# Transformer block chain on one core: weight tiles 256 bytes apart, shorter inverse-root steps, layer norm statistics by feature-wide products

**Profiler page.** The page is one execution under the profiler, slowest core; times in us unless marked ns, Lnnn a source line. Parts: engine busy times, 40 slices in busy tenths (PEclk is TensorE's granted clock), DMA queues, the critical chain, the costliest instruction groups (busy, mean ns, idle before and its releaser), DMA issues.

```text
span 1772.8 us, 23331 instructions
## 1 busy us (share of the span) xinstructions
PE 1750.4 (99%) x9576; PEld 1495.6 (84%) x9576; DVE 987.4 (56%) x1416; ACT 670.4 (38%) x940; POOL 1.9 (0%) x11
## 2 busy tenths in 40 slices
PE   9999999999999999999999999999999999999999
PEld 7788998888889988998888889888887888888787
DVE  4776753424247576753434347747677665356555
ACT  4555341313133566441313134435355232222332
POOL 0000000000000000000000000000000000000000
PEclk9999999999999999999999999999999999999999
DMA  6222322222222122223222222221222223322341
GB/s 218 96 92 93 126 96 95 95 95 95 95 96 97 71 72 72 75 76 112 90 101 95 95 95 96 72 72 68 76 84 72 95 95 118 119 95 95 118 143 72
DMA packets 28884, 169.73 MB, mean 96 GB/s; under 512 B 2880, under 2 KB 7680, under 8 KB 9728
## 3 DMA queue, kind: packets, MB, share of 16 engines
q1 hardware_dynamic: 22592, 156.44, 24.8%
q10 hardware_dynamic: 6208, 12.08, 2.0%
HBM read 166.39 MB, written 5.27 MB: 97 GB/s over the span
## 4 chain that ended last, share of the span: by engine, by line
PE 89%; DVE 5%; ACT 3%; issue 1%; DMA 1%; SPq 0%; DVEq 0%; ACTq 0%
PE ps L1759 28%; PE ps L1761 27%; PE ps L1760 27%; PE ps L1896 2%; DVE w_lo L952 1%; PE ps L1963 1%; ACT w_hi L443 1%; DMA stage<-slabs 1%; PE ps L1875 1%; PE ps L2133 0%; ACT y L611 0%; PE ps L2265 0%; ACT act_hi L616 0%; PE ps L2040 0%; PE ps L1830 0%
## 5 line engine op out<-in xcount | busy, mean ns | idle before, releaser
L1759 PE MATMUL ps<-act_hi,w_lo 128*128 128x512 f32 (+1 forms) x1512 | 547.0, 362 | 6.7 <-DVE act_lo L952 2.9
L1761 PE MATMUL ps<-act_lo,w_hi 128*128 128x512 f32 (+1 forms) x1512 | 539.7, 357 | 0.0
L1760 PE MATMUL ps<-act_hi,w_hi 128*128 128x512 f32 (+1 forms) x1512 | 539.6, 357 | 0.0
L443 ACT ACTIVATE w_hi<-stage 128x2048 fp32r<-128x2048 f32 (+4 forms) x147 | 268.2, 1824 | 386.0 <-PE ps L1761 385.4
L952 DVE TENSOR_TENSOR w_lo<-stage,w_hi 128x2048 fp32r<-128x2048 f32 (+6 forms) x152 | 323.4, 2128 | 88.3 <-ACT w_hi L443 81.0
L1759 PEld LDWEIGHTS ps<-act_hi,w_lo 128*128 128x128 f32 x1512 | 285.7, 189 | 53.7 <-issue 7.6
L1761 PEld LDWEIGHTS ps<-act_lo,w_hi 128*128 128x128 f32 x1512 | 285.5, 189 | 41.7
L1760 PEld LDWEIGHTS ps<-act_hi,w_hi 128*128 128x128 f32 x1512 | 285.4, 189 | 40.9 <-issue 1.0
L1759 PE MATMUL ps<-hid_hi,w_lo 128*128 128x512 f32 (+1 forms) x608 | 218.4, 359 | 2.1 <-DVE w_lo L952 2.1
L1761 PE MATMUL ps<-hid_lo,w_hi 128*128 128x512 f32 (+1 forms) x608 | 216.9, 357 | 0.0
L1760 PE MATMUL ps<-hid_hi,w_hi 128*128 128x512 f32 (+1 forms) x608 | 215.3, 354 | 0.0
(11 more groups left out here) (304 smaller groups left out, 2166.6 us busy)
## 6 DMA issues: line engine op xcount, KB each, us to landing
stage<-slabs SPq DMA_DIRECT2D x147, 1024.0 KB, 4.8
bias_rows<-bias_line ACTq DMA_DIRECT2D x1, 3072.0 KB, 13.8
strips<-dilated ACTq DMA_DIRECT2D x2, 1024.0 KB, 4.8
y<-x_t ACTq DMA_DIRECT2D x3, 512.0 KB, 9.0
out<-y ACTq DMA_DIRECT2D x3, 512.0 KB, 2.6
strips<-bias_rows ACTq DMA_DIRECT2D x1, 1024.0 KB, 5.8
strips<-bias_rows ACTq DMA_DIRECT2D x2, 512.0 KB, 3.7
stage<-slabs SPq DMA_DIRECT2D x3, 256.0 KB, 8.6
```

Of the source, the lines that this page charges most:

```text
L443: nc.scalar.activation(w_hi[p][:, 0:w], stage[s][:, 0:w], ACT.Copy).then_inc(cast_hi, 1)
L1759: mm(out, l_lo, r_hi, start=start, stop=False, skip_group_check=shared)
L1760: mm(out, l_hi, r_hi, start=False, stop=False, skip_group_check=shared)
L1761: return mm(out, l_hi, r_lo, start=False, stop=stop, skip_group_check=shared)
```

**Starting point.**

| | before |
|---|---|
| median of 3 runs | 1774.2 us (1772.81 to 1774.4) |
| profiled execution | 1774.56 us, span 1772.8 us |
| PE busy (matmul) | 1750.4 us (99%), 9576 instructions |
| PE weight loads busy | 1495.6 us (84%) |
| DVE busy | 987.4 us (56%) |
| ACT busy | 670.4 us (38%) |
| chain that ended last | PE 89%, DVE 5%, ACT 3%, issue 1%, DMA 1% |
| granted TensorE clock | 0.998 |
| DMA | 169.73 MB, mean 96 GB/s |
| matmuls 128x512 of the slab products, act, hid, h, o and c operands | 3 x (1048 + 416 + 176 + 80 + 52) |
| matmuls 128x256 of the slab products | 3 x (464 + 192 + 96 + 96) |

**Task.**

```python
def _layernorm(x, g, b):
    xf = x.astype(jnp.float32)
    mu = xf.mean(-1, keepdims=True)
    var = jnp.square(xf - mu).mean(-1, keepdims=True)
    return ((xf - mu) * lax.rsqrt(var + LN_EPS) * g + b).astype(x.dtype)

def rmsnorm(a, g):
    af = a.astype(jnp.float32)
    af = af * lax.rsqrt(jnp.mean(af * af, axis=-1, keepdims=True) + EPS)
    return (af * g.astype(jnp.float32)).astype(a.dtype)

# first block, DEPTH = 2, alpha = sqrt(2)
        x = _layernorm(alpha * x + y, ln_mix_g[l], ln_mix_b[l])
        x = _layernorm(alpha * x + _mlp(x, mlp_w_up[l], mlp_w_down[l]), ln_mlp_g[l], ln_mlp_b[l])
...
# second block
    h = rmsnorm(x, g_mix[i])
    z = h @ w_in[i]
    ...
    h = rmsnorm(x, g_ffn[i])
    gate = causal_dwconv3(h @ w_gate[i], ffn_conv_w[i], ffn_conv_b[i])
    x = x + (jax.nn.silu(gate) * (h @ w_up[i])) @ w_down[i]
    ple_gate = jax.nn.sigmoid(rmsnorm(x, g_ple[i]) @ w_ple_gate[i])
```

**Change tried.** The w_hi and w_lo tiles become 256 bytes longer, so each of them starts 256 bytes further along than the one before would have it, and slabs of the half-width products start 64 bytes into their tile. A few other tiles get padding or another order. The layer norms' squares are summed like the means, with one fp32 matmul of 256 columns per half against the matrix of 1/1024, and the inverse root is worked out for every partition, without token columns and without the spread. Tiles 4 to 7 are centred after the first two pairs are scaled. ScalarE squares the root (with half the scale inside), so the Newton step takes two products on VectorE where it took three. The sums of the mixed norm (g_mix) are asked for at step 6 of the slab before, and its spread at step 2 of the next. In the MLA part the cast of slab 4 and one rope step move behind two scalings.

```diff
...
@@ -92,6 +92,15 @@
     return 1 + max(n for n in range(g) if place(n) == place(g))
+APART = 256
+BY_HALVES = {f + k for f in AFTER_NORM for k in range(-3, 3)} | {DIL_A + 2, DIL_B + 2}
+def first_weight(g):
+    return 16 if g in BY_HALVES else 0
@@ -169,8 +178,8 @@
         stage = [keep(f"stage{s}", [P, SLAB]) for s in range(2)]
-        w_hi = [keep(f"w_hi{s}", [P, SLAB], F32R) for s in range(2)]
-        w_lo = [keep(f"w_lo{s}", [P, SLAB], F32R) for s in range(2)]
+        w_hi = [keep(f"w_hi{s}", [P, SLAB + APART // 4], F32R) for s in range(2)]
+        w_lo = [keep(f"w_lo{s}", [P, SLAB + APART // 4], F32R) for s in range(2)]
         act_hi = keep("act_hi", [P, KT, T], F32R)
@@ -194,7 +203,7 @@
         rden = keep("rden", [P, 4 * 16])
-        negsink = keep("negsink", [P, 16])
+        negsink = keep("negsink", [P, 16 + 48])
         ps = ctx.enter_context(nc.psum_tensor("ps", [P, 8, BANK], F32))
@@ -226,23 +235,24 @@
         strips, top_strips = part(top, ("strips", [P, SLAB], F32))
-        w_hi2, w_lo2, _ = part(top_strips, ("w_hi2", [P, SLAB], F32R), ("w_lo2", [P, SLAB], F32R))
+        w_hi2, w_lo2, _ = part(top_strips, ("w_hi2", [P, SLAB + APART // 4], F32R),
+                                ("w_lo2", [P, SLAB + 16], F32R))
         w_hi.append(w_hi2)
         w_lo.append(w_lo2)
         o_hi, o_lo, gap = part(0, ("o_hi", [P, KT, T], F32R), ("o_lo", [P, KT, T], F32R))
         swa_k_hi, swa_k_lo, _ = part(gap, ("swa_k_hi", [P, 2, T], F32R), ("swa_k_lo", [P, 2, T], F32R))
         dv_hi, dv_lo, top = part(gap, ("dv_hi", [P, 2, T], F32R), ("dv_lo", [P, 2, T], F32R))
         assert top <= top_strips - SLAB
-        (sq_hi, sq_lo, sv_hi, sv_lo, s_prob, s_pt_hi, s_pt_lo, _) = part(
-            top_strips, ("sq_hi", [P, 4, T], F32R), ("sq_lo", [P, 4, T], F32R), ("sv_hi", [P, 8, 3 * 64], F32R),
+        (sq_hi, sq_lo, _, sv_hi, sv_lo, s_prob, s_pt_hi, s_pt_lo, _) = part(
+            top_strips, ("sq_hi", [P, 4, T], F32R), ("sq_lo", [P, 4, T], F32R), ("apart", [P, APART // 4 + 16], F32), ("sv_hi", [P, 8, 3 * 64], F32R),
             ("sv_lo", [P, 8, 3 * 64], F32R), ("s_prob", [P, 2, BAND.total], F32), ("s_pt_hi", [P, BAND.total], F32R),
             ("s_pt_lo", [P, BAND.total], F32R))
         dq_hi, dq_lo, dk_hi, dk_lo, top = part(
             top_strips, ("dq_hi", [P, 2, T], F32R), ("dq_lo", [P, 2, T], F32R), ("dk_hi", [P, 2, T], F32R),
             ("dk_lo", [P, 2, T], F32R))
-        u_pad, d_prob, d_pt_hi, d_pt_lo, rstd2, _ = part(
-            top, ("u_pad", [P, 2, T + 2], F32), ("d_prob", [P, 2, CAUSAL.total], F32),
-            ("d_pt_hi", [P, CAUSAL.total], F32R), ("d_pt_lo", [P, CAUSAL.total], F32R), ("rstd2", [P, T], F32))
+        d_prob, d_pt_hi, d_pt_lo, rstd2, u_pad, _ = part(
+            top, ("d_prob", [P, 2, CAUSAL.total], F32), ("d_pt_hi", [P, CAUSAL.total], F32R),
+            ("d_pt_lo", [P, CAUSAL.total], F32R), ("rstd2", [P, T], F32), ("u_pad", [P, 2, T + 2], F32))
...
@@ -440,7 +452,8 @@
                     act.wait_ge(slab_done, place_free(g) + more)
-                nc.scalar.activation(w_hi[p][:, 0:w], stage[s][:, 0:w], ACT.Copy).then_inc(cast_hi, 1)
+                o = first_weight(g)
+                nc.scalar.activation(w_hi[p][:, o:o + w], stage[s][:, 0:w], ACT.Copy).then_inc(cast_hi, 1)
@@ -448,10 +461,19 @@
-            def wide_roots(name, dst, sums, scale):
+            def wide_roots(name, dst, square, sums, scale):
                 act.wait_ge(wide_sum, WIDE[name])
-                nc.scalar.activation(dst, sums, RSQRT, scale=float(scale), bias=eps[:, 1:2]).then_inc(wide_root, 1)
+                link(nc.scalar.activation(dst, sums, RSQRT, scale=float(scale), bias=eps[:, 1:2]))
+                nc.scalar.activation(square, dst, ACT.Square, scale=float((scale / 2) ** 0.5)).then_inc(wide_root, 1)
+            def half_roots(n, h):
+                act.wait_ge(mean_done, 2 * n + h + 1)
+                nc.scalar.activation(sum1[:, half_cols(h)], ps[:, 4 + 2 * h, 0:HALF], ACT.Square).then_inc(mean_squared, 1)
+                act.wait_ge(half_var, 2 * n + h + 1)
+                link(nc.scalar.activation(sum2[:, half_cols(h)], stat[:, half_cols(h)], RSQRT))
+                nc.scalar.activation(sum1[:, half_cols(h)], sum2[:, half_cols(h)], ACT.Square, scale=float(0.5 ** 0.5))                    .then_inc(half_root, 1)
@@ -516,7 +538,7 @@
                 cast(g + 2)
-            wide_roots("mla_q", sum1[:, :], ps[:, 4, :], D / Q_RANK)
+            wide_roots("mla_q", sum1[:, :], stat[:, :], ps[:, 4, :], D / Q_RANK)
             for t in range(3):
...
@@ -622,7 +644,7 @@
                     squares(0, j)
-                root(f"ln{n}a", 2, 0)
+                half_roots(n, 0)
                 cast(first + 4)
@@ -631,7 +653,7 @@
                 cast(first + 6)
-                root(f"ln{n}b", 2, 2)
+                half_roots(n, 1)
                 apply(1, range(4))
...
@@ -981,10 +1004,10 @@
                 dve.wait_ge(wide_root, WIDE[name])
-                link(nc.vector.scalar_tensor_tensor(dst, sums, float(RMS_EPS / scale), root, ALU.add, ALU.mult))
-                link(nc.vector.scalar_tensor_tensor(dst, dst, float(-0.5 * scale), root, ALU.mult, ALU.mult))
-                return nc.vector.scalar_tensor_tensor(dst, dst, 1.5, root, ALU.add, ALU.mult)
+                link(nc.vector.scalar_tensor_tensor(dst, sums, float(RMS_EPS / scale), dst, ALU.add, ALU.mult))
+                return nc.vector.scalar_tensor_tensor(dst, dst, 1.5, root, ALU.subtract, ALU.mult, reverse0=True)
@@ -1109,33 +1132,32 @@
-                def over_tiles(bank, tiles):
-                    return ps[:, bank, 0:HALF].unsqueeze(1).broadcast_to([P, tiles, HALF])
+                def over_tiles(part, tiles):
+                    return part.unsqueeze(1).broadcast_to([P, tiles, HALF])
+                def centre(h, t, tiles):
+                    c = half_cols(h)
+                    return nc.vector.tensor_tensor(y[:, t:t + tiles, c], y[:, t:t + tiles, c],
+                                                   over_tiles(ps[:, 4 + 2 * h, 0:HALF], tiles), ALU.subtract)
                 def statistics(h):
-                    c, at, name, bank = half_cols(h), 2 * h, f"ln{n}{'ab'[h]}", 5 + 2 * h
-                    def centre(t, tiles):
-                        return nc.vector.tensor_tensor(y[:, t:t + tiles, c], y[:, t:t + tiles, c],
-                                                       over_tiles(bank - 1, tiles), ALU.subtract)
-                    v, q = tok_v[:, at:at + 2], tok_q[:, at:at + 2]
-                    dve.wait_ge(tok_sums, NORM[name])
-                    link(nc.vector.tensor_copy(q, ps[:, bank, 0:2]))
-                    link(nc.vector.tensor_tensor(q, q, q, ALU.mult))
-                    link(nc.vector.tensor_tensor(v, ps[:, bank, 4:6], q, ALU.subtract))
-                    nc.vector.tensor_scalar(v, v, 0.0, LN_EPS, ALU.max, ALU.add).then_inc(var_ready, 1)
-                    dve.wait_ge(mean_done, 2 * n + h + 1)
-                    centre(0, 2)
-                    invert_root(name, 2, at)
-                    centre(2, 2)
-                    link(centre(4, 4))
+                    c, bank = half_cols(h), 5 + 2 * h
+                    v, q, r = stat[:, c], sum1[:, c], sum2[:, c]
+                    dve.wait_ge(mean_squared, 2 * n + h + 1)
+                    dve.wait_ge(half_squares, 2 * n + h + 1)
+                    link(nc.vector.tensor_tensor(v, ps[:, bank, 0:HALF], q, ALU.subtract))
+                    nc.vector.tensor_scalar(v, v, 0.0, LN_EPS, ALU.max, ALU.add).then_inc(half_var, 1)
+                    centre(h, 0, 2)
+                    centre(h, 2, 2)
+                    dve.wait_ge(half_root, 2 * n + h + 1)
+                    link(nc.vector.tensor_tensor(q, v, q, ALU.mult))
+                    link(nc.vector.scalar_tensor_tensor(rstd[:, c], q, 1.5, r, ALU.subtract, ALU.mult, reverse0=True))
                 def scale(h, p):
-                    c, bank = half_cols(h), 5 + 2 * h
-                    nc.vector.tensor_tensor(y[:, 2 * p:2 * p + 2, c], y[:, 2 * p:2 * p + 2, c], over_tiles(bank, 2),
-                                            ALU.mult).then_inc(norm_z, 1)
+                    c = half_cols(h)
+                    nc.vector.tensor_tensor(y[:, 2 * p:2 * p + 2, c], y[:, 2 * p:2 * p + 2, c],
+                                            over_tiles(rstd[:, c], 2), ALU.mult).then_inc(norm_z, 1)
@@ -1152,9 +1174,9 @@
                 statistics(0)
-                dve.wait_ge(spread_done, NORM[f"ln{n}a"])
                 scale(0, 0)
                 scale(0, 1)
+                link(centre(0, 4, 4))
                 add_half(1, 1)
@@ -1171,9 +1193,9 @@
                 statistics(1)
-                dve.wait_ge(spread_done, NORM[f"ln{n}b"])
                 scale(1, 0)
                 scale(1, 1)
+                link(centre(1, 4, 4))
                 for p in range(4):
...
@@ -1272,12 +1294,12 @@
```

(65 more changed lines are left out.)

**After the run.** The edit saved 1.1% of the run time.

The changed kernel takes 1755.07 us (median of 4 runs, 1753.93 to 1756.59) beside 1774.21 us for the kernel before: ratio 0.9894, 95% interval 0.9877 to 0.9911, that is 19.1 us less. The forecast was 1764 us, in a range of 1756 to 1771.

A forecast was written before the change was run, and what follows sets the result against it. The prediction took TensorE, busy 99% of the span, to bound the kernel end to end. Its terms summed as 1774.2 - 6 (small products) - 2 (wait) - 2 (addresses) = 1764 us, range 1756 to 1771.

The forecast's parts named there:

- TensorE's small products: In eight half norms, small records leave TensorE's queue and one fp32 product comes: 7.1 us net by busy time, counted 6 us.
- The wait for the normalized activations: At the norms, a 2.9 us wait in two waits; first scaled tiles come over a microsecond earlier, counted 2 us.
- Centring late: In the norms, four tiles centred after the first scalings help the first scaled tiles come earlier; inside the wait's 2 us.
- The addresses: In some 5,400 products of 512 columns, place in memory may set the pace: none to some 6 us, counted 2 us.
- The rival for slower: New addresses put every product one pace step slower, 12 us and more, ending about 1779 us; chance of slower 0.04.

**Why the prediction was right on the side and too small in size.**

**What made it faster.** The norm work and the addresses both did, each also without the other. With the new norm work at the old addresses the kernel took 1762.95 us, 11.3 us less than before; with the new addresses and the old norm work 1766.5 us, 7.7 us less; with both 1755.07 us, 19.1 us less. The forecast of 1764 us is nearly 9 us too slow: 5.7 us of that are the addresses, 3.3 us the norm work. TensorE bounds the kernel throughout (busy 99% of the span before and after), so each microsecond taken from its queue counts unless VectorE then keeps it waiting.

**TensorE's small products: the step held.** The prediction took 12.5 us of busy time removed against 5.4 added, and counted 6 us for the overlap. One-column sums and spreads went, one fp32 product of 256 columns per half came. By the distance from the start of a small product to the next start, they took 12.1 us before and 5.5 us with the new norm work at the old addresses, about 7 us less (64, 16 and 32 records of 17.9 us busy became 32 records of 8.8 us).

**The wait for the normalized activations: the step failed.** The prediction read PE's 2.9 us wait for act_lo as the norms' and counted 2 us for its end. That wait stands in the first 40 us, at the loading of x, and stayed; at the norms TensorE waited 0.9 us for act_lo. What the norms' part held instead was another wait, 1.8 us for a bank that VectorE emptied late because the mixed norm's root came late. It went with the earlier sums of that norm: with these put back alone the kernel took 1764.69 us in place of 1762.95, and the 1.82 us wait was there again. The prediction had not counted that move at all. Nor had it counted 1.2 us in the MLA part, a wait for ScalarE that also went with the norm work; what removed it was not tried.

**Centring late: a term that was folded into the failed one.** The prediction took it as part of those 2 us. With the four last tiles centred before the root, and all else of the new norm work kept, the kernel took 1769.38 us in place of 1762.95: 6.4 us of the 11.3 hang on it. No wait of that size shows this in the kernel before. There, in the second half of the first norm, the first low part was ready 8.5 us behind the last small product of the sums, and TensorE came 9.2 us behind it. With the new norm work TensorE comes after 8.8 us, since the spread is gone, and the low part is ready after 8.1 us with the late centring and 9.5 with the early one. VectorE's way from the sums to the first scaling says why: 3.6 us before, 4.0 with the new statistics over 256 columns and early centring, 2.8 with late centring. So the late centring pays for the slower statistics and makes room for what TensorE saved; the price can't be read from the kernel before. What it gives with the old statistics was not tried.

**The addresses: the term that was mis-sized, 2 us for 7.7.** This is the largest part of the miss. The prediction saw two paces for the product of 512 columns (226.7 and 228.9 ns) and rightly suspected the place in memory, but it allowed 6 us at most, counted a third of it, and counted no gain for the half-width products of 256 columns. The wide ones gave about what those two paces say: with the padding that brings operand and weights to the same offset within 256 bytes, those of the MLPs and the feed-forward network fell from 687 to 680 ns for three, 4.0 us in all. But the half-width ones want the opposite: at the same offset they take 360 ns for three, and with their weights 64 bytes further 340 or 353. With the padding alone, added to the new norm work, the two effects nearly cancelled (1761.98 us against 1762.95). With the 64 bytes taken out of the full change it took 1761.84 us, so they are worth 6.8 us there. The 256 bytes between the weight tiles, which gave the change its name, are worth nothing measurable by themselves: 1761.98 us without, 1761.84 with them. The norm work has a share in this pace. With the new addresses and the old norm work, 255 half-width products were at 340 ns for their three matmuls and 492 at 353; the pace fell from 340 to 353 at seven of the eight spread products. With the spreads gone 541 were at 340 and 211 at 353. That the spreads do it is read from the traces; no run removed them alone.

**What came back.** From the change without the 64 bytes to the full change, the starts of the half-width products draw together by some 12 us, and the time fell by 6.8 us. TensorE's waits rose from 14.3 to 19.6 us. Of these 5.3 us, 1.5 stand in the first 40 us, ahead of any half-width product. The other 3.8 us stand behind, most of them where TensorE now reaches the normalized tiles and the banks before VectorE is done with them.

**The rival for slower.** The prediction gave a slower end, every product a step slower at the new addresses, 1779 us. Something of the kind exists, but only for the half-width products: the padding alone put nearly all of them at 360 ns, and cost about as much as the wide ones gained.

**The range.** 1756 to 1771 us ended just above the 1755.07 us measured. It rested on 2 us for the addresses, and had no place for a gain in the half-width products, nor for the norm work giving 11.3 us and not 8.

On the two reads, the Trainium skill says in "TensorE: Matmul & The Clock Gate", section "Step-by-step: what each phase is for", that loading the next weights doesn't steal SBUF read bandwidth from the running matmul. The traces here do show that the pace depends on where the weights lie: moving them by 64 bytes, and nothing else, took three half-width matmuls from 360 ns to 340 or 353, with no wait between them. Whether read bandwidth is the reason, no run shows. The Trainium skill's section "Back-to-back issue gap" on the same page gives 262 cycles for an isolated matmul of 256 columns and 518 for 512, by estimate 109 and 216 ns at 2.4 GHz. The spacings measured here, at a granted clock of 1.0 in those stretches, are 113 to 120 ns and 227 to 229 ns, all above it.

**What to carry to other kernels.**

In a kernel that TensorE bounds, measure the distance between starts of equal matmuls by tile, not the busy share: a second value of 1% or 6% more is a cost in every one of thousands, and moving a tile by 64 bytes may remove it. Try each width by itself, since the offset that was good for 512 columns was bad for 256. When TensorE's queue gets shorter, shorten the VectorE chain it waits for by as much, and look up at what time a wait stands before giving it to a stage.

**What was not expected of the hardware.**

- The pace of a product goes with the byte offset of its tiles: 680 or 687 ns for three matmuls of 512 columns, 340, 353 or 360 for three of 256. For 256 columns it is the offset between the weights and the streamed operand; for 512 only the operand's was changed.
- At an offset of 64 bytes the half-width products have two values, 340 and 353 ns, which last over several slabs and differ between kernels whose tiles lie at the same addresses. In the kernel with the new addresses and the old norms, the pace fell from 340 to 353 at seven of the eight spread products (four short matmul records each). What chooses between the two otherwise stays open; no run was made for it.
- The order of VectorE's centring was worth 6.4 us, though the kernel before shows no wait of that size for it.
